# Block-product up projections: input sums on VectorE alone, eight plain tiles ahead of the pairs and none behind, squares of the plain tiles on ScalarE

## What was changed

All four input sums are now made by VectorE, each of them whole, ahead of the weight splits that follow; GpSimd only makes the weight sums, and in the order S1, S2, S4, S3. The plain tiles are the first eight, and no plain tile comes behind the pairs. ScalarE applies ReLU and then the square to a plain tile, straight into `uT`. Within a pair TensorE takes the products whose input is no sum first (A11, A12, S4) and then S2, S1, S3, A22; the additions are ordered to match. The first four row blocks of the down projection are split into the buffer of the first two input sums, ScalarE's part during the last pair, VectorE's after that pair's additions but the last one. The down projection's first product waits for all but the last of these additions. The semaphore counts that follow from the new numbering are left out below.

```diff
@@ -74,9 +74,10 @@
 HALF = D // 2
 
 UPS = ("up0", "up1")
-NCL, CL0 = 8, 6
+NCL = 8
 NPAIR = (NFF2 - NCL) // 2
-LHS = ("A11", "S2", "S1", "S3", "A12", "A22", "S4")
+LHS = ("A11", "A12", "S4", "S2", "S1", "S3", "A22")
+SUMS = ("S1", "S2", "S4", "S3")
 NSUM = 7
 
 QOFF = {3: 0, 2: 512, 0: 896, 1: 1024}
...
@@ -737,8 +720,10 @@
 
             if name == "w_o" and k < 4:
                 return HX2h[:, k, :], HXl[:, k, :]
+            if name == "down" and k < 4:
+                return HX2h[:, k, :], HX2h[:, 4 + k, :]
             if name in EARLY and k < 4:
-                return HX2h[:, k, :], HX2h[:, 4 + k, :]
+                return HX2l[:, (2 * k + 4) % KD, :], HX2l[:, (2 * k + 5) % KD, :]
             h, l = pair(name == "w_o")
             return h[:, k % KD, :], l[:, k % KD, :]
 
...
@@ -869,49 +854,25 @@
 
                 n, name = 4 + 2 * l, UPS[l]
 
-                def lhs_sums(q, parts):
-
-                    i = slot_at[name, CL0 // 2 + q]
-                    at = 4 * (NPAIR * l + q)
-                    for part in parts:
...
-                pool.wait_ge(x_ready, 4 * n)
-                pool.wait_ge(ht_vec, ht0(n) + 2 * KD)
-                g.tensor_tensor(rhs_raw(0, 0), rhs("B12")[1].bitcast(F32), rhs("B11")[1].bitcast(F32),
-                                ALU.subtract).then_inc(rhs_part, 1)
-                pool.wait_ge(rhs_sum, 2 * l + 2)
-                pool.wait_ge(ps_full, GT[name][0] + 2)
-                g.tensor_tensor(rhs_raw(2), rhs_raw(1), rhs("B11")[0].bitcast(F32), ALU.subtract).then_inc(rhs_part, 1)
-                g.tensor_tensor(rhs_raw(3), rhs("B21")[0].bitcast(F32), rhs_raw(1), ALU.subtract).then_inc(rhs_part, 1)
+                def lhs_sums(q):
+
+                    i = slot_at[name, NCL // 2 + q]
+                    at = len(SUMS) * (NPAIR * l + q)
+                    pool.wait_ge(ring_full[place(i)], full_after[i])
+                    if q:
+                        pool.wait_ge(w_lo, unit_at[name, "S1", q - 1] + 1)
+                    g.tensor_tensor(lhs(i, "S1"), lhs(i, "A21"), lhs(i, "A22"), ALU.add).then_inc(lhs_sum, 1)
+                    pool.wait_ge(lhs_sum, at + 1)
+                    g.tensor_tensor(lhs(i, "S2"), lhs(i, "S1"), lhs(i, "A11"), ALU.subtract).then_inc(lhs_sum, 1)
+                    pool.wait_ge(lhs_sum, at + 2)
+                    g.tensor_tensor(lhs(i, "S4"), lhs(i, "A12"), lhs(i, "S2"), ALU.subtract).then_inc(lhs_sum, 1)
+                    g.tensor_tensor(lhs(i, "S3"), lhs(i, "A11"), lhs(i, "A21"), ALU.subtract).then_inc(lhs_sum, 1)
+
                 pool.wait_ge(t_full, 8 * n)
-                lhs_sums(0, ("S1", "S2", "S3"))
-                pool.wait_ge(rhs_part, 5 * l + 2)
-                g.tensor_tensor(rhs_raw(2), rhs_raw(2), rhs("B11")[1].bitcast(F32), ALU.subtract).then_inc(rhs_part, 1)
-                pool.wait_ge(rhs_part, 5 * l + 3)
-                g.tensor_tensor(rhs_raw(3), rhs_raw(3), rhs("B21")[1].bitcast(F32), ALU.add).then_inc(rhs_part, 1)
-                lhs_sums(0, ("S4",))
-                for q in range(1, NPAIR):
-                    lhs_sums(q, ("S1", "S2", "S3", "S4"))
-                pool.wait_ge(w_lo, unit_at[name, "S4", NPAIR - 1] + 1)
+                for q in range(NPAIR):
+                    lhs_sums(q)
                 if gain is not None:
+                    pool.wait_ge(w_lo, unit_at[name, "S1", NPAIR - 1] + 1)
                     pool.dma_start(GB[:, :], gain.to_broadcast([P, D])).then_inc(gain_in, 16)
 
...
@@ -1597,55 +1558,51 @@
             def mlp(name, l):
 
                 def ready(k):
-                    if CL0 <= k < CL0 + 2 * NPAIR:
-                        q = (k - CL0) // 2
-                        return sq_ready, NPAIR * l + q + 1
-                    return u_ready, up_done(l, k if k < CL0 else k - 2 * NPAIR)
+                    if k < NCL:
+                        return u_ready, NFF + NCL * l + k + 1
+                    return sq_ready, NPAIR * l + (k - NCL) // 2 + 1
 
                 def plain(c):
-                    if l or c >= 2:
-                        act.wait_ge(u_ready, up_done(l, c - 2) if c >= 2 else up_done(0, NCL + c - 2))
                     wait_group(name, c)
-                    a.activation(relu_buf(l, c), bank[c % 4 if c < CL0 else c][:, :], ACT.Relu) \
-                        .then_inc(ps_free["act"], 1)
+                    a.activation(uT[:, c, :], bank[c % 4][:, :], ACT.Relu).then_inc(ps_free["act"], 1)
+                    act.wait_ge(ps_free["act"], GT[name][2] + c + 1)
+                    a.activation(uT[:, c, :], uT[:, c, :], ACT.Square).then_inc(u_ready, 1)
 
                 def rhs_high(i):
-                    act.wait_ge(*((rhs_sum, 2 * l + i + 1) if i < 2 else (rhs_part, 5 * l + i + 2)))
+                    act.wait_ge(rhs_sum, 4 * l + i + 1)
                     copy(rhs_sums(i)[0], rhs_raw(i)).then_inc(rhs_hi, 1)
 
-                for c in range(CL0):
-                    plain(c)
-                    if c < 2:
-                        rhs_high(c)
-                    split(upto(unit_at[name, c]) if c >= 2 else unit_at[name, 4])
-                    if c == 4:
-                        rhs_high(2)
-                        rhs_high(3)
                 def squares(q):
-                    n, f = NPAIR * l + q, CL0 + 2 * q
+                    n, f = NPAIR * l + q, NCL + 2 * q
                     x = uT[:, f:f + 2, :].rearrange("p f t -> p (f t)")
                     act.wait_ge(st_sum, NSUM * (n + 1))
                     chain(a.activation(x, x, ACT.Relu))
                     chain.settle()
                     a.activation(x, x, ACT.Square).then_inc(sq_ready, 1)
 
+                for c in range(NCL):
+                    plain(c)
+                    if c in (1, 2, 3, 4):
+                        rhs_high(c - 1)
+                    if c >= 2:
+                        split(upto(unit_at[name, c]))
                 for q in range(NPAIR):
                     n = NPAIR * l + q
                     split(upto(unit_at[name, "A11", q]))
                     act.wait_ge(st_full, len(LHS) * n + 2)
                     if n:
-                        act.wait_ge(st_sum, NSUM * n - 2)
+                        act.wait_ge(st_sum, NSUM * (n - 1) + 2)
                     copy(st_m1, st_bank(q, 0)).then_inc(st_keep, 1)
-                    for part in LHS[1:]:
+                    for j, part in enumerate(LHS[1:]):
                         split(upto(unit_at[name, part, q]))
-                        if part == "S2" and q:
+                        if part == "A12" and q:
                             squares(q - 1)
+                        if q == NPAIR - 1 and part in ("S2", "S1"):
+                            act.wait_ge(st_full, len(LHS) * n + j + 2)
+                            for k in (0, 1) if part == "S2" else (2, 3):
+                                act.wait_ge(*ready(k))
+                                copy(row_x(f"down{l}", k)[0], uT[:, k, :]).then_inc(x_hi, 1)
                 squares(NPAIR - 1)
-                plain(CL0)
-                split(unit_at[name, NFF2 - 2] + HL)
-                act.wait_ge(st_full, len(LHS) * NPAIR * (l + 1))
-                rows_begin(uT, f"down{l}", ready)
-                plain(CL0 + 1)
                 rows_split(f"down{l}", uT, ready)
 
@@ -2411,79 +2368,75 @@
             def mlp(name, l):
 
                 nh = 4 + 2 * l
-
-                def squared(c):
-                    vec.wait_ge(ps_free["act"], GT[name][2] + c + 1)
-                    r = relu_buf(l, c)
-                    v.tensor_tensor(uT[:, tile_of(c), :], r, r, ALU.mult).then_inc(u_ready, 1)
+                down = f"down{l}"
 
                 def rhs_low(i):
                     vec.wait_ge(rhs_hi, 4 * l + i + 1)
-                    if i == 1:
-                        vec.wait_ge(rhs_part, 5 * l + 3)
                     v.tensor_tensor(rhs_sums(i)[1], rhs_raw(i), rhs_sums(i)[0].bitcast(F32),
                                     ALU.subtract).then_inc(rhs_lo, 1)
 
+                def part_of(dst, x, y, op):
+                    chain(v.tensor_tensor(dst, x, y, op))
+                    chain.settle()
+
+                (b11, b11l), (b12, b12l), (b21, b21l), (b22, b22l) = (
+                    [x.bitcast(F32) for x in rhs(part)] for part in ("B11", "B12", "B21", "B22"))
+                t1, t2, t3, t4 = (rhs_raw(i) for i in range(4))
                 vec.wait_ge(ht_vec, ht0(nh) + 2 * KD)
-                chain(v.tensor_tensor(rhs_raw(0), rhs("B12")[0].bitcast(F32), rhs("B11")[0].bitcast(F32),
-                                      ALU.subtract))
-                chain.settle()
-                vec.wait_ge(rhs_part, 5 * l + 1)
-                v.tensor_tensor(rhs_raw(0), rhs_raw(0), rhs_raw(0, 0), ALU.add).then_inc(rhs_sum, 1)
-                vec.wait_ge(rhs_sum, 2 * l + 1)
-                chain(v.tensor_tensor(rhs_raw(1), rhs("B22")[0].bitcast(F32), rhs_raw(0), ALU.subtract))
-                chain.settle()
```

(117 more changed lines are left out.)

## The computation

```python
def rms_norm(x, w):
    xf = x.astype(jnp.float32)
    y = xf * lax.rsqrt(jnp.mean(xf * xf, axis=-1, keepdims=True) + EPS)
    return (y * w.astype(jnp.float32)).astype(x.dtype)

def squared_relu_mlp(h, w_up, w_down):
    u = jax.nn.relu(h @ w_up)
    return (u * u) @ w_down
...
        ff = squared_relu_mlp(rms_norm(h, mlp_norm_pre[layer]), mlp_w_up[layer], mlp_w_down[layer])
        h = h + rms_norm(ff, mlp_norm_post[layer])
```

## Baseline

| | us |
|---|---|
| median of 3 timed executions | 2059.22 (2059.07 to 2059.31) |
| profiled execution | 2060.41 |
| span of its core | 2057.4 |
| TensorE matmuls busy | 2024.0 (98% of the span) |
| VectorE busy | 1229.5 (60%) |
| ScalarE busy | 921.1 (45%) |
| GpSimd busy | 439.3 (21%) |

### Profiler output for the unedited kernel

How to read it: one execution, slowest core, us unless ns; L and a number is a source line. 1 busy time by engine, 2 the same in 40 slices (tenths; PEclk the granted TensorE clock), 3 DMA queues, 4 the chain that set the end, 5 groups by cost and what they waited for, 6 DMA issues and landing times.

```text
span 2057.4 us, 31767 instructions
## 1 busy us (share of the span) xinstructions
PE 2024.0 (98%) x12798; PEld 1698.1 (83%) x12798; DVE 1229.5 (60%) x2048; ACT 921.1 (45%) x1692; POOL 439.3 (21%) x412
## 2 busy tenths in 40 slices
PE   8999999999999999999999899999999999999998
PEld 7987567888888888888889899888877788998887
DVE  4745667555555344676677997333654559995334
ACT  4345674443433234423345466222545554564222
POOL 7500000100000000223332763000533115660000
PEclk9999999999999999999999999999999999999999
DMA  6336413243332222222222233223323221333222
GB/s 169 100 103 87 53 42 103 82 123 84 101 103 103 83 108 86 94 83 83 63 63 83 82 104 133 87 98 103 124 82 103 73 83 41 104 103 133 103 83 82
DMA packets 167534, 191.17 MB, mean 93 GB/s; under 512 B 18818, under 2 KB 137133, under 8 KB 167389
## 3 DMA queue, kind: packets, MB, share of 16 engines
q1 hardware_dynamic: 163469, 175.25, 26.9%
q0 software_dynamic: 3904, 13.90, 3.6%
q10 hardware_dynamic: 16, 0.00, 0.0%
HBM read 181.79 MB, written 7.34 MB: 92 GB/s over the span
## 4 chain that ended last, share of the span: by engine, by line
PE 92%; DVE 5%; ACT 1%; issue 1%; POOL 0%; DMA 0%; SPq 0%; POOLq 0%; DVEq 0%; ACTq 0%
PE bank L2759 27%; PE bank L2656 8%; PE bank L2658 8%; PE bank L2657 8%; PE bank L3369 4%; PE bank L3371 4%; PE bank L3370 4%; PE bank L2695 2%; PE bank L3272 1%; PE bank L2929 1%; PE bank L2697 1%; PE bank L2696 1%; PE bank L3274 1%; DVE WHL L1791 1%; PE bank L3273 1%; PE bank L3293 1%
## 5 line engine op out<-in xcount | busy, mean ns | idle before, releaser
L1791 DVE TENSOR_TENSOR WHL<-raw,WHL 128x1024 fp32r<-128x1024 f32 (+2 forms) x357 | 446.0, 1257 | 441.9 <-ACT WHL L1116 441.7
L1116 ACT ACTIVATE WHL<-raw 128x1024 fp32r<-128x1024 f32 (+2 forms) x357 | 335.3, 941 | 556.6 <-PE bank L2759 334.2
L2759 PE MATMUL bank<-WHL,HXh 128*128 128x512 f32 x1344 | 362.2, 390 | 0.0
L2656 PE MATMUL bank<-HXh,WHL 128*128 128x512 f32 x752 | 300.0, 399 | 5.0 <-DVE WHL L1791 5.0
L2759 PEld LDWEIGHTS bank<-WHL,HXh 128*128 128x128 f32 x1344 | 251.3, 188 | 52.8 <-issue 1.2
L2658 PE MATMUL bank<-HXh,WHL 128*128 128x512 f32 x752 | 294.4, 391 | 0.0
L2657 PE MATMUL bank<-HXl,WHL 128*128 128x512 f32 x576 | 225.7, 392 | 0.0
L2759 PE MATMUL bank<-WHL,HXl 128*128 128x512 f32 x672 | 208.4, 389 | 0.0
L2656 PEld LDWEIGHTS bank<-HXh,WHL 128*128 128x128 f32 x752 | 141.8, 189 | 39.3 <-DVE WHL L1791 5.9
L927 POOL TENSOR_SCALAR small<-small 128x1 f32<-128x1 f32 x24 | 7.8, 324 | 772.4 <-ACT PB L1204 772.3
L2658 PEld LDWEIGHTS bank<-HXh,WHL 128*128 128x128 f32 x752 | 142.0, 189 | 30.5
(11 more groups left out here) (378 smaller groups left out, 4432.0 us busy)
## 6 DMA issues: line engine op xcount, KB each, us to landing
raw<-in_mlp_w_up_dram SPq DMA_DIRECT2D x64, 512.0 KB, 4.7
raw<-in_mlp_w_down_dram SPq DMA_DIRECT2D x64, 512.0 KB, 4.0
raw<-in_w_up_dram SPq DMA_DIRECT2D x44, 512.0 KB, 5.1
raw<-in_a_w_in_dram SPq DMA_DIRECT2D x32, 512.0 KB, 4.6
raw<-in_w_in_dram SPq DMA_DIRECT2D x22, 512.0 KB, 4.6
raw<-in_w_down_dram SPq DMA_DIRECT2D x22, 512.0 KB, 3.7
raw<-in_w_kv_dram SPq DMA_DIRECT2D x16, 512.0 KB, 4.2
rel_dram<-GB POOLq DMA_DIRECT2D x1, 5120.0 KB, 54.5
```

The lines of the kernel that those rows point to most:

```text
L1116: return a.activation(dst, src, ACT.Copy, **k)
L1791: v.tensor_tensor(dst(1), src, dst(0).bitcast(F32), ALU.subtract).then_inc(w_lo, 1)
L2656: m.matmul(b[:, :], w[0][:, k, :], x[0][:, k, :], start=(k == 0), stop=False)
L2759: ins = m.matmul(ybank(tt, h, 1 if name == "down" else 0)[:, :], x, w[:, h * HALF:(h + 1) * HALF], start=(k == 0 and i == 0), stop=(k == n ...
```

## On the chip

The kernel now needs 0.61% less time.

The kernel after the change takes 2046.57 us (median of 4 executions, 2045.74 to 2047.49); the kernel before, beside it, 2059.18 us. The ratio is 0.9939, 95% interval 0.9922 to 0.9956: 12.6 us faster. The profiled execution took 2045.74 us with a span of 2043.5 us, 13.9 us less than the span before. (In the kernel before, the first up projection, with its last two plain tiles, ends at 1284.0 us and not at 1279.)

What follows compares the result with a forecast made beforehand. The prediction took TensorE to set the end, its matmuls filling 98% of the span. Removing 15 us of gaps and slow clock, with about 5 us returning, gave about 10 us gained: 2049.5 us, range 2045 to 2056.

Steps and rivals of the forecast that it cites:

- TensorE's matmuls stay the same and only gaps and clock move: Whole span: TensorE's matmuls fill 98%, their number and sizes stay, so the change can only move its gaps and clock.
- VectorE is late because of GpSimd: Tile 4 to each MLP's first pairs: GpSimd's simultaneous sums make VectorE's 1024-element operations take 3.44 us, against 1.22.
- The change adds about six sums of 1.22 us to VectorE: Start of the up stage: VectorE loses six squares and GpSimd's interference but gains about six sums of 1.22 us.
- The gaps and the slow clock cost 7.5 us in each MLP: Tile 4 to first pairs: 5.8 us of waits plus 1.7 us of slow clock per MLP, all expected to go.
- The slow clock's part: After the 2.5 us wait: clock at 1.2 GHz for about 3.4 us, estimated to cost 1.7 us in each MLP.
- A gap of about 2.2 us comes at the end of each up stage: After the last pair: VectorE needs 3.5 us with handover, TensorE has 1.4 us of product left, so stands about 2.2 us.
- The possible further cost of a clock drop: Behind the new end-of-stage gap: a short clock drop could raise the two MLPs' cost from 4.4 to up to 8 us.
- The sum, 15 minus 5, about 10 us: Both MLPs: 15 us of gaps and slow clock removed, about 5 us returning at up-stage ends, about 10 us gained.
- The strongest way to end slower, waits inside the pairs: Inside 22 pairs: 0.8 us TensorE waits in each add 17 us, giving about 2066 us; slower overall had chance 0.05.

## Review

### Why the prediction was right in direction and short in size

**The main cause.** TensorE sets the end, and at the start of each up projection it waited for VectorE. VectorE was not idle there (19.62 of 20 us, then 20.00 of 20 busy) but slow, because GpSimd made input sums and weight sums at the same time: VectorE's operations of 1024 elements took up to 3.44 us instead of 1.22. Taking the input sums off GpSimd cures this. With that one part alone, on the kernel before, the time fell from 2059.5 to 2045.2 us, as much as with the whole change (2046.6). Putting five sums that nothing uses on GpSimd, at the start of each up projection of the changed kernel, brought it to 2060.6 us.

**The forecast of about 2049.5 us, faster, held.** The measured 2046.57 us lies in its range of 2045 to 2056, 2.9 us below the middle forecast. Its steps:

- *TensorE's matmuls stay the same and only gaps and clock move.* Right: the stage's loss against the free pace, 9.2 us before and 2.0 after in each MLP, accounts for the 13.9 us in the spans to about 0.3 us.
- *VectorE is late because of GpSimd.* Right, and shown both ways by the two runs just told. The Trainium skill, page "SBUF — State Buffer", section "Who interferes with whom", says that a VectorE instruction with two SBUF inputs contends with a GpSimd instruction that reads SBUF; the page's section "SBUF: two separate sides" says that the one that starts first keeps the shared ports for its whole length. This case agrees. In the kernel before, a GpSimd sum started at 1121.11 us and took 2.40 us; a split of VectorE that started 0.13 us behind it took 3.34 us, which is the wait for that sum's end and about 1.1 us. With the five unused sums, five operations of each engine took turns, one of each in about 3.35 us. The first of these sections says that a VectorE instruction with at most one SBUF input, outside certain modes, does not contend with GpSimd. Here too the trace agrees: the additions of the pairs, with one input in PSUM, kept their 0.41 us while GpSimd was busy for 50 of 80 us.
- *The change adds about six sums of 1.22 us to VectorE.* It adds five: nine operations on the input sums after, four before. Each takes the 1.22 us that it was priced at, with GpSimd at rest.
- *The gaps and the slow clock cost 7.5 us in each MLP.* This is the term that was too small: it measured 9.2. It was summed from the idle time in the list of waits (5.8 us), and that time ends where a matmul's modelled end lies, about 0.2 us into each gap. By the starts of the matmuls the gaps are 6.9 us, with two short ones (0.26 and 0.5 us) that the list counts small or not at all. The slow clock's part was right, about 1.6 us against 1.7; restarts of about 0.1 us behind each gap make up the rest.
- *A gap of about 2.2 us comes at the end of each up stage.* Right: 1.85 us idle, 2.0 by the starts. The operations came as priced: four additions in 1.4 us (the last ending at 1275.0), a split of 1.22 us, the first low half of 0.7 us; the first product of the down projection started at 1276.88 us. The possible further cost of a clock drop did not show in the profiled execution.
- *The sum, 15 minus 5, about 10 us.* With the measured terms it is 18.3 minus 4.0, 14.3 us; the timed medians differ by 12.6.
- *The strongest way to end slower, waits inside the pairs.* It did not come about. VectorE's busy time there rose from 74.85 to 78.75 of 80 us, and TensorE had no wait in that window.

**What the prediction gave to the parts was not tested by its sum.** It named the sums, the squares and the two tiles moved ahead together, with no price for each. Alone, the squares on ScalarE brought 7.6 us (2051.9 us). Alone, the eight tiles ahead brought nothing (2059.7 us), because the end of the stage then costs a gap of 3.3 us and a slow clock that costs 2.9 us in each MLP. The changed kernel has a softer form of that gap, 2.0 us, since four row blocks are prepared during the last pair; the kernel with the input sums alone has no such gap and a rest of 1.07 us at tile 5. Its executions (2044.44 to 2045.77 us) lie at or below those of the whole change (2045.74 to 2047.49), so the other parts brought no gain that shows on top of the input sums. (The two were timed in different sets; the kernel before took 2059.51 us in the one and 2059.18 in the other.)

**What stays open.** The timed gain, 12.6 us, is smaller than the 13.9 us of the profiled pair, and the changed kernel's executions spread over 1.75 us where those before spread over 0.24 in the same set. The spans of the four executions are 2043.5, 2045.2, 2043.5 and 2044.8 us, and the one of 2045.2 has a mean clock of 0.998 where the others have 0.999. A slow stretch behind the new gap in some executions would fit that one, but the only trace kept, of a span of 2043.5, has none, so this is not shown. The new order of the products was not run by itself.

### What to carry to other kernels

When an engine that feeds TensorE is busy without a pause, compare the duration of one and the same operation in different stretches before counting its operations: here a helper's work made each of them up to 2.8 times as long, and giving the busy engine more work of its own, with the helper silent, made it faster. Moving cover from the end of a stage to its start moves the gap as well; price what then stands uncovered. Take gaps from the starts of the matmuls, not only from the idle time, where they are short.

### What the runs showed of the hardware

- Two-input operations of 1024 elements: VectorE alone 1.22 us, GpSimd alone about 2.4 us, both at once 3.3 to 3.4 us for VectorE and, behind its first, 3.27 us for GpSimd, near the sum of the two, 3.6 us. Sharing the work between them in the same stretch lost time: one operation of each took about 3.35 us, where two on VectorE alone take 2.44.
- A split of 512 elements on VectorE, 0.69 us alone, took up to 2.89 us beside GpSimd: what it cost went with the length of GpSimd's operation (2.85 us there) and not with its own.
- Behind a gap of 2.4 us (squares on ScalarE), 2.5 us (kernel before), 3.2 us (eight tiles ahead) and 5.2 us (idle sums) the granted clock fell to the lower of its two levels, 1.2 GHz; in the profiled execution of the changed kernel it stayed at the upper, 2.4 GHz, behind a gap of 1.85 us (all as idle time).
